# Transformer layer on eight cores: the second w_in slab and the cached keys requested after the eighth w_ada slab has landed

## The edit

Before GpSimd asks for the second w_in slab it waits until the eighth w_ada slab of the first norm has landed. GpSimd issues in order, so whatever follows in its program (the cached keys, the third w_in slab, later slabs) is asked for after that as well.

```diff
             for key, parts in SLABS:
                 where = PLACE[key][1]
                 for k in FREED[key]:
                     pool.wait_ge("pe", "slab", k)
+                if key == ("win", 512):
+
+                    pool.wait_ge(PLACE[("ada", 0, 3)][1], "landed", ("ada", 0, 3))
                 if key == ("wo", 3):
 
                     pool.wait_ge("dve", "oa", len(UNITS) - 1)
```

## What the kernel has to compute

```python
def modulation(cvec, w_ada, b_ada):
    m = (jax.nn.silu(cvec) @ w_ada + b_ada)[..., None, :]
    return jnp.split(m, N_MOD, axis=-1)

def in_projection(h, P):
    q, k, v, u, vb, ga, gb = jnp.split(h @ P['w_in'], SPLITS, axis=-1)
    ...

def latent_layer(x, mods, k_ctx, v_ctx, P):
    sh1, sc1, g1, sh2, sc2, g2 = mods
    h = rms_norm(x, P['n_mix_pre']) * (1 + sc1) + sh1
    q, k, v, u, vb, ga, gb = in_projection(h, P)
    o_a = neighbourhood_attention(q, k, v, k_ctx, v_ctx, P['rpb'])
    y = merge_branches(o_a, u, vb, ga, gb, P)
    x = x + g1 * rms_norm(y, P['n_mix_post'])
    return ffn_residual(x, sh2, sc2, g2, P)
```

## The kernel as it stood

| what | us |
|---|---|
| time, median of 3 (lowest, highest) | 2121.9 (2121.24, 2122.29) |
| time of the profiled execution | 2126.52 |
| its span on the slowest core (core 4) | 2125.5 |
| spans of all cores | 2094.0 to 2125.5 |
| TensorE busy | 1880.3 (88%) |
| DMA on the chain that ended last | 16%: w_in 8%, w_ada 4%, w_down 2%, w_o 1% |
| TensorE's wait for w_ada ahead of line 509 (whole span) | 100.5 |

### Its profile

One profiled execution on the slowest core, in us unless ns is written; L12 is line 12 of the kernel. 1 busy time (PEld: TensorE's weight loads), 2 busy tenths in 40 slices (PEclk: granted clock), 3 DMA queues, 4 the chain that ended last, 5 costly groups with the idle time before them and its releaser, 6 DMA issues.

```text
span 2125.5 us, 22177 instructions; the slowest of 8 cores (2094.0 to 2125.5 us)
## 1 busy us (share of the span) xinstructions
PE 1880.3 (88%) x8955; PEld 878.6 (41%) x9124; DVE 453.7 (21%) x748; ACT 339.5 (16%) x683; POOL 142.2 (7%) x145
## 2 busy tenths in 40 slices
PE   0547999786998998999699999999999999999994
PEld 0423554322444444444255444444444444444441
DVE  0421220632234122121255201110110110001113
ACT  2301111253321000111044200000000000001100
POOL 1000000000000000000101000000000000000000
PEclk9868999698999999999899999999999999999997
DMA  9999489439895777775944956666666654556498
GB/s 227 151 154 187 70 127 155 65 67 133 125 141 77 108 115 120 126 119 100 187 149 127 132 72 74 74 75 73 73 78 80 80 67 75 87 87 119 69 186 252
DMA packets 236692, 243.53 MB, mean 115 GB/s; under 512 B 3696, under 2 KB 224432, under 8 KB 231984
## 3 DMA queue, kind: packets, MB, share of 16 engines
q0 software_dynamic: 224944, 188.49, 64.7%
q1 hardware_dynamic: 10496, 45.22, 6.4%
q10 hardware_dynamic: 1152, 8.39, 1.0%
HBM read 409.57 MB, written 21.00 MB: 203 GB/s over the span
## 4 chain that ended last, share of the span: by engine, by line
PE 77%; DMA 16%; DVE 2%; issue 2%; another core or an unknown queue 2%; ACT 1%; POOL 0%; DVEq 0%; ACTq 0%; POOLq 0%
PE bank L528 53%; PE bank L808 13%; DMA big<-w_in 8%; DMA big<-w_ada 4%; PE bank L529 4%; DMA big<-w_down 2%; DMA big<-w_o 1%; PE bank L582 1%; DVE big L1165 1%; PE bank L670 1%; PE bank L509 1%; PE bank L521 1%; PE bank L671 1%; PE bank L766 1%
## 5 line engine op out<-in xcount | busy, mean ns | idle before, releaser
L528 PE MATMUL bank<-big 128*128 128x512 bf16 x5686 | 1315.9, 381 | 58.8 <-DMA big<-w_in 27.5
L528 PEld LDWEIGHTS bank<-big 128*128 128x128 bf16 x5818 | 571.9, 99 | 739.8 <-issue 88.3
L808 PE MATMUL bank<-big 128*128 128x512 bf16 x1380 | 307.3, 383 | 23.3 <-DMA big<-w_down 20.6
L808 PEld LDWEIGHTS bank<-big 128*128 128x128 bf16 x1408 | 138.4, 98 | 192.2 <-issue 29.3
L1314 DVE TENSOR_TENSOR big<-bank,big 128x512 bf16<-128x512 f32 x88 | 60.8, 691 | 542.1 <-PE bank L529 537.4
L529 PE MATMUL bank<-big 128*128 128x512 bf16 x422 | 159.1, 377 | 0.9
L1002 ACT ACTIVATE big<-bank 128x512 f32<-128x512 f32 x88 | 52.5, 597 | 543.6 <-PE bank L529 543.5
L509 PE MATMUL bank<-big 128*32 128x512 bf16 x384 | 31.1, 453 | 100.5 <-DMA big<-w_ada 100.5
L1026 DVE COPY big<-bank 128x512 f32<-128x512 f32 x24 | 16.6, 690 | 345.3 <-PE bank L509 344.9
L957 ACT ACTIVATE big<-bank 128x512 bf16<-128x512 f32 x64 | 38.2, 597 | 309.7 <-PE bank L529 309.7
L1324 DVE TENSOR_TENSOR big<-bank,big 128x512 f32<-128x512 f32 x32 | 22.1, 691 | 244.3 <-ACT big L1009 244.3
(11 more groups left out here) (128 smaller groups left out, 826.2 us busy)
## 6 DMA issues: line engine op xcount, KB each, us to landing
big<-w_ada POOLq DMA_DIRECT2D x24, 2048.0 KB, 31.0
big<-w_in POOLq DMA_DIRECT2D x18, 2048.0 KB, 27.5
big<-w_down POOLq DMA_DIRECT2D x20, 1408.0 KB, 12.3
big<-w_gate POOLq DMA_DIRECT2D x22, 1024.0 KB, 10.9
big<-w_up POOLq DMA_DIRECT2D x22, 1024.0 KB, 16.9
big<-xin SPq DMA_DIRECT2D x2, 4096.0 KB, 32.2
big<-xin SPq DMA_DIRECT2D x8, 1024.0 KB, 5.7
x1s<-big ACTq DMA_DIRECT2D x8, 1024.0 KB, 4.3
```

Of the source, the lines that this page charges most:

```text
L528: T.matmul(ps, lhsT=lhs(k), rhs=rhs(k), start=(k == 0), stop=False)
L808: mm = T.matmul(ps[:, :], lhsT=actT[t // 4][:, kk * 11 + k, (t % 4) * 128:(t % 4 + 1) * 128], rhs=w[:, k, :], start=(kk == 0 and k == 0), ...
```

## A guess before measuring

Up to the second w_in slab the kernel was taken as bound by its loads. Saving 4 us on the eighth w_ada slab and adding 2 us of new wait gave -2 us: 2120.0 us, range 2111 to 2127 us.

## Measured

Run time went down by 0.64%.

The kernel takes 2110.1 us (median) against 2122.1 us in the same runs; the ratio is 0.9936 with a 95% interval of 0.992 to 0.9951, so about 13.6 us are gone. (Executions in which one die ran at a visibly lower clock are left out of the ratio but not of the medians, which lie 12.0 us apart.) The profiled execution took 2108.12 us, with spans of 2078.8 to 2107.1 us over the cores.

The account below looks back on a forecast made before the run.

Parts of the forecast that it names:

- the first term of the sum: TensorE's wait for the eighth w_ada slab of the first norm: its sooner landing was to save 4 us.
- Where the time is bound: Up to the second w_in slab TensorE waits for loads, 13.09 us for the eighth w_ada slab, all on the path.
- a part was given back later: After the start of the kernel: nothing of the 2 us gained was expected to be given back.
- two thoughts: Eighth w_ada slab: restoring a 16.9 us interval saves 5.6 us; engines serving requests in order make the saving near nothing.
- The second thought: Eighth w_ada slab: if each DMA engine serves requests in order, later ones take nothing from it; saving near nothing.
- The new wait for the second w_in slab: TensorE, after 19.7 us of work, would wait 0 to 7.8 us for this later-requested slab; taken as 2 us.
- The halo rows: Their request moves with the landing, with some 20 us more before TensorE wants them; nothing added.
- The strongest way to the other side: Eighth w_ada slab lands as before, second w_in slab takes 27.5 us: adds 7.8 us, 2129.7 us; slower had chance 0.24.

## Looking back

### Why the prediction was wrong: the first term of the sum was mis-sized

The change makes the kernel 13.6 us faster (ratio 0.9936), because the eighth w_ada slab of the first norm, for which TensorE waits, lands 14.9 us sooner once no other load is queued behind it: at 162.0 instead of 176.9 us, mean of the eight cores. Forecast were 2120.0 us, 2 us less than before, with a range down to 2111; measured 2110.1.

- Where the time is bound. It was said that TensorE waits for loads in this stretch and that every microsecond of it lies on the path. This held: the second w_in slab was started on 15.1 us sooner on core 4 (182.41 against 197.47 us), and the request for a w_ada slab some 110 us further on came 15.4 us sooner in the mean of the cores (291.0 against 306.4 us). Whether a part was given back later, which the forecast put at nothing, is measured less sharply: the mean span of the cores fell by 15.5 us in the two profiled executions (2110.1 to 2094.6), but by 12.0 us between the means of 17 executions of the kernel before and four of the kernel after (2105.9 to 2093.9).
- The saving on the eighth slab is the step that failed. It was put at 4 us and measured 14.9 us, mean of the cores. The 4 us came from two thoughts. The first took 16.9 us, the interval between the two slabs before, as the best that the eighth could do, which caps the saving at 5.6 us; but that interval was itself one with other loads behind it. Without them the eighth came 10.1 us after the seventh on core 4 (13.09 us of waiting became 2.97), and the seventh 3.4 us sooner too (155.3 to 151.9 us). The second thought was that engines which serve requests in order take nothing from an earlier one. Loads did land in the order in which they were asked for; but a load is carried out in 16 shares, each counted by one increment of its semaphore, and it has landed only when all 16 have. Before the change ten shares were in by 154 us and the last six came at 161 to 177 us, while on core 4 the queue moved 3,358 packets of later loads until the last of them was in. With nothing behind it the last share came at 162 us.
- What shows the cause. With only the second w_in slab asked for as early as before the change the eighth landed at 164.6 us, with the third alone at 165.8, with the cached keys alone at 163.1, with the second slab and the keys at 170.4, with all three at 176.9, with none at 162.0. No single load does the harm by itself; it grows with the bytes queued behind, and most when the third slab comes on top of the other two: from the middle share to the last it took 15.6 us without the third slab and 24.9 with it. These are single executions, and about 2 us between two of them is noise. A load with as many rows as a slab and a sixteenth of the bytes did none (159.9 us), so it is not the act of asking for a load.
- The Trainium skill, page "DMA: Bandwidth & Descriptors", section "Why a DMA increments its semaphore by 16 and not by 1", says that a DMA runs on up to 16 engines which finish independently, and that only the full count means that the data is there. This trace agrees: 16 increments, the first at 144 and the last at 177 us.
- The new wait for the second w_in slab, put at 2 us, was nothing on core 4 and at most 0.9 us on any core. The slab is asked for 0.4 us after the landing and came in 19.3 us, just inside the 20.4 us of work that TensorE has there. Loads of w_in before the change took up to 59.5 us because others were ahead of them; this one found an empty queue, and its 16 shares came within 1.9 us (179.8 to 181.7 us), although 2.5 slabs were asked for behind it within 4 us.
- The halo rows, put at nothing, were nothing: asked for at 181.77 us, landed at 195.2, wanted at 210 (core 4).
- The strongest way to the other side (the slab comes no sooner and the next takes 27.5 us, 2129.7 us) did not come about in either half.

The trace of the kernel before had the evidence. On core 4, by 153.8 us the queue had moved 18,546 packets, and the nine slabs up to the eighth w_ada slab (eight of w_ada and the first of w_in) hold 18,576. A slab that lands 24 us after its queue has moved enough for it is waiting for late shares, and what the others do meanwhile is the thing to ask about.

Open is what the engines share. Before and after the change the queue of GpSimd, while it alone kept the engines full, moved 145 to 167 GB/s, and a packet of 1 KB took 98 ns in the median; it took 98 ns as well when most engines were idle (155 to 162 us after the change), so the usual packet does not go faster alone. What made the shares drift apart in the first place is not shown. The traces do not tell which engine a share belongs to, and all eight cores changed at once, so the runs do not say whether a late share is slowed by its own core's early engines or by those of all cores. The slabs are read as float32 and written at half the bytes, so 154 GB/s written (the full queue before the change) is an estimated 308 GB/s read. The Trainium skill, page "HBM Reference", section "Specifications (TRN2)", gives about 358 GB/s as a core's part when both cores of a pair stream; no run here shows that this binds. From 20 to 45 us, where SyncE's loads of x run beside the slabs, core 4's queues wrote 1.67 MB from slabs and 4.95 MB of x, an estimated 332 GB/s read, so 308 GB/s is not the most that a core can read here.

### What to carry to other kernels

A load is as late as its last share. When one engine waits for a certain load, compare what its queue has moved with what that load and those before it hold; if the bytes are there long before the landing, hold back what is queued behind it until it has landed, provided that the next load, from an empty queue, comes in less time than the work that the landing releases (here 19.3 us against 20.4 us). Half a slab behind cost 0.3 to 1.1 us (no more than the noise), a whole one 2.6 to 3.8, two and a half all of the 14.9: it is deep queues that hurt, and only once the shares have drifted apart in a queue that has long been full. A late request for the next thing can be nearly free, and a queue that has run dry starts with its shares together again.

### What the runs showed of the hardware

- The 16 shares of a load drift apart while the queue never runs dry. Before the change the time from the first to the last share of a load (mean of the cores) grew from 6.9 us for the first slab to 33 us for the ninth (the eighth of w_ada) and 39 us for the third w_in slab. After the queue had run dry it was 1.7 us before the change and 2.2 us after it, the latter with 2.5 slabs asked for behind the load.
- Late shares are made up more slowly while more is queued behind them. From the middle to the last share of the same slab it took 24.9 us with 2.5 slabs behind it, 13.5 with one and 10.1 with none.
- Packets are slower in the mean, not in the median, when all engines are busy. In the queue of GpSimd on core 4, those of 1 KB took 125 ns in the mean from 162 to 170 us before the change (98 ns in the median, 650 ns and more for one in a hundred), and all 158 of them took 98 ns from 155 to 162 us after it, when few engines still had work. Whether the long ones are those of the late shares the traces do not tell.
- Letting the queue run dry cost little bandwidth afterwards: 146 GB/s from 166 to 178 us after the change, against 151 to 154 from 126 to 155 us before it, with the queue full throughout.
